# Squares of the staged input on GpSimd, a gap at a change of head, and the memory's projections woven into the first tile's

**Profile.** The page is one execution under the profiler, slowest core; times in us unless marked ns, Lnnn a source line. Parts: engine busy times, 40 slices in busy tenths (PEclk is TensorE's granted clock), DMA queues, the critical chain, the costliest instruction groups (busy, mean ns, idle before and its releaser), DMA issues.

```text
span 2673.1 us, 39954 instructions; the slowest of 8 cores (2645.0 to 2673.1 us)
## 1 busy us (share of the span) xinstructions
PE 2292.3 (86%) x10864; PEld 1029.8 (39%) x10864; DVE 1459.8 (55%) x2655; ACT 1482.6 (55%) x2554; POOL 731.3 (27%) x976
## 2 busy tenths in 40 slices
PE   3558888788888888989898899988999898999799
PEld 2223333243334433443343444434444343444233
DVE  3355676356746477365654466445564454552384
ACT  2335553256635566366764577645876357783452
POOL 1323353223322143122322133221332122321032
PEclk9779999899999999999999999999999999999899
DMA  8758789842256232752336423364233732225234
GB/s 165 148 134 182 158 181 200 239 124 93 97 167 198 72 103 80 229 138 79 102 110 203 126 80 97 107 209 123 78 98 96 205 112 80 87 71 182 79 115 137
DMA packets 120931, 353.01 MB, mean 132 GB/s; under 512 B 15984, under 2 KB 21872, under 8 KB 120176
## 3 DMA queue, kind: packets, MB, share of 16 engines
q0 software_dynamic: 70496, 254.87, 35.3%
q1 hardware_dynamic: 50224, 95.59, 12.2%
HBM read 334.18 MB, written 48.76 MB: 143 GB/s over the span
## 4 chain that ended last, share of the span: by engine, by line
PE 60%; DVE 12%; issue 9%; DMA 7%; ACT 6%; POOL 4%; DVEq 0%; SPq 0%; ACTq 0%; POOLq 0%
PE dd L541 24%; PE dd L880 8%; PE dd L842 7%; PE dd L822 6%; PE dd L662 4%; DMA kept_d<-WR 3%; PE dd L714 3%; DMA XS<-xT 2%; DVE SCR L1346 2%; POOL SCR L526 2%; DVE SCR L1402 1%; DVE HT L1182 1%; PE dd L827 1%; PE dd L617 1%; DVE SCR L1349 1%
## 5 line engine op out<-in xcount | busy, mean ns | idle before, releaser
L541 PE MATMUL dd<-HT,WR 128*128 128x512 bf16 (+1 forms) x3648 | 914.1, 388 | 60.5 <-DVE SCR L1351 24.3
L441 POOL DMA_DIRECT2D WR<-kept_d x448 | 249.9, 558 | 1206.9 <-PE dd L541 539.0
L541 PEld LDWEIGHTS dd<-HT,WR 128*128 128x128 bf16 x3648 | 355.2, 99 | 502.2 <-issue 131.9
L1094 ACT ACTIVATE PT<-dd 128x1024 bf16<-128x1024 f32 (+4 forms) x472 | 385.4, 825 | 180.3 <-PE dd L829 73.1
L1346 DVE SCALAR_TENSOR_TENSOR SCR<-dd,VEC,SCR 128x511 f32<-128x511 f32 x352 | 263.1, 747 | 292.6 <-ACT ZZ L1113 290.5
L1112 ACT ACTIVATE SCR<-dd,VEC 128x512 f32<-128x512 f32 x352 | 273.0, 776 | 176.3 <-PE dd L541 173.6
L880 PE MATMUL dd<-SCR,WR 128*128 128x512 bf16 x1408 | 345.6, 391 | 24.4 <-DMA WR<-w_dn 19.3
L526 POOL TENSOR_TENSOR SCR<-SCR 128x512 f32<-128x512 f32 x176 | 225.0, 1278 | 340.9 <-DVE SCR L1351 303.0
L822 PE MATMUL dd<-QTA,KR 80*128 80x512 bf16 x896 | 274.3, 389 | 14.9 <-ACT PT L1094 13.3
L1349 DVE SCALAR_TENSOR_TENSOR SCR<-dd,VEC,SCR 128x510 f32<-128x510 f32 x352 | 263.3, 748 | 37.4 <-DVE SCR L1346 0.9
L842 PE MATMUL dd<-PT,VA 128*128 128x512 bf16 x628 | 195.3, 393 | 59.8 <-DVE SCR L1397 55.6
(11 more groups left out here) (127 smaller groups left out, 2725.3 us busy)
## 6 DMA issues: line engine op xcount, KB each, us to landing
WR<-kept_d POOLq DMA_DIRECT2D x252, 512.0 KB, 3.9
WR<-kept_d POOLq DMA_DIRECT2D x112, 352.0 KB, 4.1
XS<-xT SPq DMA_DIRECT2D x128, 256.0 KB, 7.5
WR<-kept_d POOLq DMA_DIRECT2D x84, 256.0 KB, 3.6
kept_d<-WR POOLq DMA_DIRECT2D x36, 512.0 KB, 8.8
XT<-xT SPq DMA_DIRECT2D x64, 256.0 KB, 5.9
yT<-OST SPq DMA_DIRECT2D x64, 256.0 KB, 5.8
WR<-w_up POOLq DMA_DIRECT2D x22, 512.0 KB, 8.4
```

Source lines behind the costliest of these rows:

```text
L441: pool.dma_start(out=w_slot(n), in_=loads[n][0]).then_inc(ld_w[n % SLOTS], 16)
L541: mm = pe.matmul(PSB[bank][:, 0:cols], wt[:, k, cc * 128:(cc + 1) * 128], src[:, k, 0:cols], start=(k == 0), stop=(k == KC - 1))
L1094: act.activation(PT3[m % 3][:, q0:end], DD[m % 2][:, q0:end], AF.Exp, scale=0.125).then_inc(a_pt, 1)
```

**Starting point.**

| | before |
|---|---|
| median of 3 runs | 2672.07 us |
| lowest, highest | 2669.07, 2948.19 us |
| profiled execution: time | 2674.3 us |
| profiled execution: span of the slowest core | 2673.1 us |
| spans of the eight cores | 2645.0 to 2673.1 us |
| granted TensorE clock, mean by core | 0.952 to 0.959 |
| busy: TensorE / VectorE / ScalarE / GpSimd | 2292.3 / 1459.8 / 1482.6 / 731.3 us |
| share of the span | 86 / 55 / 55 / 27 % |
| chain of waits, by engine | TensorE 60%, VectorE 12%, issue 9%, DMA 7%, ScalarE 6%, GpSimd 4% |
| slices of 66.8 us, first four: TensorE busy, tenths | 3, 5, 5, 8 |
| the same: DMA engines busy, tenths | 8, 7, 5, 8 |
| the same: GB/s moved | 165, 148, 134, 182 |

**Computes.**

```python
h = _rms_norm(x, norm_mix_g[l])
proj = h @ w_in[l]                      # 512 pool columns, then q, k, v of 8 heads of 64
...
q = _rope(_rms_norm(q, q_norm_g[l]), pos)
k = _rope(_rms_norm(k, k_norm_g[l]), pos)
attn = _moba_attention(q, k, v)...      # own block of 256 keys, causal, and the best 3 earlier blocks
pool = _pool_mixer(u, pool_w[l], pool_scale[l])   # u = proj[..., :512]; windows 2, 4, 8, 16
x = x + jnp.concatenate([pool, attn], axis=-1) @ w_out[l]
h = _rms_norm(x, norm_xattn_g[l])
m = _rms_norm(mem, norm_mem_g[l])
x = x + _cross_attention(h, m, w_xq[l], w_xkv[l], xq_norm_g[l], xk_norm_g[l], w_xo[l])  # 4 heads of 256
h = _rms_norm(x, norm_ffn_g[l])
x = x + _conv_ffn(h, w_up[l], conv_w[l], conv_b[l], w_down[l])   # d_ff 2816, gate and val, conv of width 3
```

**Modification.** Five things change. `together` leaves a gap of two further places after the first unit of a new head and puts that unit's values matmul just before the scores three units later. The squares of the staged x and their sum over the eight chunks go from ScalarE and TensorE to GpSimd, two operations a chunk, beside every second gated product (before tile 1: every fourth piece); TensorE then adds over the partitions with a single matmul. The output projection no longer waits until the ring of the tile before is empty. The first tile squares and normalizes x from the residual's own copy, which is loaded first. The memory's norm and its projections go into the first tile's `middle`, in the places that the cross-attention has in later tiles, and their weights stand in the ring accordingly. `memory_norm`, `memory_keys` and `memory_values` on ScalarE and VectorE follow TensorE's order.

```diff
@@ -23,6 +23,7 @@
 EPS = 1e-6
 SLOTS = 5
 LEAD = 6
+HOLD = 2
 
 V_GMIX, V_GX, V_GMEM, V_GFFN, V_PSC, V_QG, V_KG, V_XQG, V_XKG, V_CW, V_CB, NV = 0, 8, 16, 24, 32, 36, 37, 38, 40, 42, 174, 218
 C_ID, C_ONES, C_BONES, C_TRI, C_ROT, NCB = 0, 128, 256, 384, 512, 640
@@ -78,13 +79,18 @@
     first_up = next((n for n, p in enumerate(pieces) if entries[p[0]][0] == "gate"), 0)
     last = next((n for n, p in enumerate(pieces) if entries[p[0]] == ("down", 5)), len(pieces))
     lead = LEAD if i >= 0 else 2
-    at = [first_up if m < lead else first_up + (m - lead + 1) * (last - first_up) // (len(units) - lead + 1)
-          for m in range(len(units))]
+    begins = [m for m, (_, h, kt) in enumerate(units) if kt == 0 and h]
+    room = [0] * lead + [1 + (m - 2 in begins) * HOLD for m in range(lead, len(units))]
+    at = [first_up + sum(room[:m + 1]) * (last - first_up) // (sum(room) + 1) for m in range(len(units))]
     order, later, sums, m, done = [], [], [], 0, -1
+    every = 4 if i < 0 else 0
 
     def unit(m):
+
+        if m >= 3 and m - 3 in begins:
+            values(m - 3)
         order.append(("scores", m))
-        if m >= 2:
+        if m >= 2 and m - 2 not in begins:
             values(m - 2)
 
     def values(m):
@@ -115,7 +121,7 @@
             order.append(later.pop(0))
         if sums:
             order.append(sums.pop(0))
-        if done >= 0 and not later and squares:
+        if every and squares and n % every == every - 1:
             order.append(("square", squares.pop(0)))
         if k1 == PIECES[kind][-1]:
             order.append(("empty", e))
@@ -125,6 +131,8 @@
                 order.append(("act", g - 1))
             if kind == "val":
                 order.append(("gated", g))
+                if g % 2 and squares:
+                    order.append(("square", squares.pop(0)))
             if (kind, g) == ("val", NC - 1):
                 order.append(("act", NC - 1))
     while m < len(units):
@@ -137,6 +145,8 @@
         values(m - 1)
     order += later
     order += [("square", c) for c in squares]
+    if a + 1 < NT:
+        order.append(("squares", 0))
     return units, entries, order
 
 
...
@@ -306,8 +317,6 @@
         cols = src.shape[1]
         loads.append((kept_d[kept[what], :, 0:cols] if again else src, done, count, place, stores[n % SLOTS]))
 
-    for j in range(8):
-        weight(("xkv", j), w_xkv[j], *((pe_mk, 2 * j + 2) if j < 4 else (pe_mv, 2 * (j - 4) + 2)))
     for i in range(-1, NT):
         a = i + 1
         if i >= 0:
@@ -316,11 +325,16 @@
         for n in range(8):
             if i >= 0 and n >= 4:
                 weight(("xq", i, n - 4), w_xq[n - 4], pe_xq, 8 * i + 2 * (n - 4) + 2)
+            if i < 0 and n >= 4:
+                weight(("xkv", n - 4), w_xkv[n - 4], pe_mk, 2 * (n - 4) + 2)
             if a < NT:
                 weight(("qk", a, n), w_qk[n], pe_qk, 8 * a + n + 1)
         if a < NT:
             for j in range(2):
                 weight(("v", a, j), w_v[j], pe_v, 8 * a + 4 * j + 4)
+        if i < 0:
+            for j in range(4):
+                weight(("xkv", 4 + j), w_xkv[4 + j], pe_mv, 2 * j + 2)
         if i >= 0:
             for j in range(4):
                 weight(("xo", i, j), w_xo[j], pe_xw, 8 * i + 2 * j + 2)
...
@@ -416,10 +428,7 @@
 
 
     def pool_program(pool):
-        pool.dma_start(out=CB[:], in_=cst_d).then_inc(ld_pool, 16)
-        pool.dma_start(out=PW[:], in_=pool_w).then_inc(ld_pool, 16)
-        for s in range(2):
-            pool.dma_start(out=KR[64:80, s, :], in_=oneh_d).then_inc(ld_pool, 16)
+        pool.dma_start(out=CB[:], in_=cst_d).then_inc(ld_cb, 16)
         own_n = [0]
 
         def own(ins):
...
@@ -469,6 +478,8 @@
             for n in range(4, 8):
                 if main:
                     refill("xq", i, n - 4)
+                else:
+                    refill("xkv", n - 4)
                 if ahead:
                     rope_add(a, n - 2)
                     refill("qk", a, n)
@@ -477,6 +488,9 @@
                 refill("v", a, 0)
                 rope_add(a, 7)
                 refill("v", a, 1)
+            if not main:
+                for j in range(4):
+                    refill("xkv", 4 + j)
             if main:
                 for j in range(4):
                     refill("xo", i, j)
...
@@ -503,10 +517,32 @@
                 else:
                     own(ins)
 
+        def square(a, c):
+
+            pool.wait_ge(ld_xs[c % 4], 16 * ((16 * (a - 1) + c) // 4 + 1))
+            x = XS[:, c % 4, :]
+            if c == 0:
+                pool.tensor_tensor(ACC[:], x, x, op=ALU.mult).then_inc(g_sq, 1)
+                return
+            own(pool.tensor_tensor(x, x, x, op=ALU.mult))
+            own_wait()
+            pool.wait_ge(g_sq, 8 * (a - 1) + c)
+            if c < 7:
+                pool.tensor_tensor(ACC[:], ACC[:], x, op=ALU.add).then_inc(g_sq, 1)
+                return
+            if a >= 2:
+                pool.wait_ge(pe_sx, 8 * (a - 1))
+            else:
+                pool.wait_ge(pe_s1, 8)
+            pool.tensor_tensor(SQX[:, 0, :], ACC[:], x, op=ALU.add).then_inc(g_sq, 1)
+
         for n in range(SLOTS):
             load(n)
-        for j in range(8):
-            refill("xkv", j)
+        for n in range(2):
+            store(n)
+        pool.dma_start(out=PW[:], in_=pool_w).then_inc(ld_pool, 16)
+        for s in range(2):
+            pool.dma_start(out=KR[64:80, s, :], in_=oneh_d).then_inc(ld_pool, 16)
         for i in range(-1, NT):
             a = i + 1
             middle(i)
@@ -526,10 +562,12 @@
                     pool.tensor_tensor(VL[m % 2], GA[m % 2], VL[m % 2], op=ALU.mult).then_inc(g_mul, 1)
                 elif what == "sum":
                     sums(i, *m)
+                elif what == "square":
+                    square(a + 1, m)
 
 
     def pe_program(pe):
-        pe.wait_ge(ld_pool, 16 * 4)
+        pe.wait_ge(ld_cb, 16)
 
         def weights(*key):
             n = first[key]
...
@@ -542,38 +580,40 @@
                                start=(k == 0), stop=(k == KC - 1))
             return mm
 
-        def memory():
+        def memory_squares():
             for c in range(KC):
                 pe.wait_ge(a_sm, c + 1)
-                pe.matmul(PSB[7][:, 0:256], ONES, SQM[:, c % 2, 0:256], start=(c == 0), stop=(c == 7)).then_inc(pe_sm, 1)
-            for j in range(4):
-                wt = weights("xkv", j)
-                if j == 0:
-                    pe.wait_ge(v_mh, 8)
-                if j >= 2:
-                    pe.wait_ge(v_mk, 2 * (j - 2) + 2)
-                for dc in range(2):
-                    project(3 * (j % 2) + dc, wt, dc, HT, cols=256).then_inc(pe_mk, 1)
-                for dc in range(2):
-                    pe.wait_ge(a_sm, 8 + 2 * j + dc + 1)
-                    pe.matmul(PSB[3 * (j % 2) + 2][:, 0:256], ONES, SQM[:, dc, 0:256], start=(dc == 0),
-                              stop=(dc == 1)).then_inc(pe_sm, 1)
+                pe.matmul(PSB[3][:, 0:256], ONES, SQM[:, c % 2, 0:256], start=(c == 0), stop=(c == 7)).then_inc(pe_sm, 1)
+
+        def memory_keys(hd):
+            wt = weights("xkv", hd)
+            if hd == 0:
+                pe.wait_ge(v_mh, 8)
+            if hd >= 2:
+                pe.wait_ge(v_mk, 2 * (hd - 2) + 2)
+            for dc in range(2):
+                project(2 * (hd % 2) + dc, wt, dc, HT, cols=256).then_inc(pe_mk, 1)
+
+        def memory_key_squares(hd):
+            pe.wait_ge(a_r2, 2 * hd + 7)
+            for dc in range(2):
+                pe.wait_ge(a_sm, 8 + 2 * hd + dc + 1)
+                pe.matmul(PSB[B_SQ][:, 0:256], ONES, SQM[:, dc, 0:256], start=(dc == 0), stop=(dc == 1)).then_inc(pe_sm, 1)
+
+        def memory_values():
             pe.wait_ge(v_mk, 8)
-            for j in range(4):
-                wt = weights("xkv", 4 + j)
-                for mt in range(2):
-                    g = 2 * j + mt
-                    if g >= 7:
-                        pe.wait_ge(v_mv, g - 6)
-                    for k in range(KC):
-                        mm = pe.matmul(PSB[g % 7][:, 0:256], HT[:, k, mt * 128:(mt + 1) * 128], wt[:, k, :],
-                                       start=(k == 0), stop=(k == 7))
-                    mm.then_inc(pe_mv, 1)
-            pe.wait_ge(v_mv, 8)
-
-        def first_norm(a, c):
-
-            pe.wait_ge(a_s1, 8 * a + c + 1)
+            for g in range(8):
+                wt = weights("xkv", 4 + g // 2) if g % 2 == 0 else wt
+                if g >= 4:
+                    pe.wait_ge(v_mv, g - 3)
+                for k in range(KC):
+                    mm = pe.matmul(PSB[g % 4][:, 0:256], HT[:, k, (g % 2) * 128:(g % 2 + 1) * 128], wt[:, k, :],
+                                   start=(k == 0), stop=(k == 7))
+                mm.then_inc(pe_mv, 1)
+
+        def first_norm(c):
+
+            pe.wait_ge(a_s1, c + 1)
```

(100 more changed lines are left out.)

4 lines of the change are left out of this document (1 added, 3 removed).

**Forecast.** TensorE was taken to bound the kernel, busy 2292.3 of 2673.1 us. The terms 45 + 22 + 20 - 12 + 6 + 22 summed to 103 us gained, so 2570 us, range 2525 to 2632.

**After the run.** New time over old: 0.992, so faster.

| | before | after |
|---|---|---|
| median | 2675.14 us (10 runs) | 2652.57 us (10 runs) |
| lowest | 2667.39 us | 2647.04 us |
| ratio to before, 95% interval | | 0.992 (0.990 to 0.9939) |
| profiled execution: time / span of the slowest core | 2674.3 / 2673.1 us | 2666.7 / 2665.7 us |
| granted TensorE clock, mean by core | 0.952 to 0.959 | 0.945 to 0.952 |

A forecast was written before the change was run, and what follows sets the result against it.

The forecast's parts named there:

- Head: Before the first tile's scores: starting projections near 31 us instead of 75.28 looks possible; weight loads and stores limit the gain to 22 us.
- Squares: Squares of the staged x, moved to GpSimd: 22 us of matmuls and 20 of waits gained, 12 us charged.
- 22 of matmuls: On TensorE, 49 of the 64 ones-matmuls go, at 0.452 us each: 22 us.
- 20 of waits: The ones-matmuls' waits for ScalarE are 34.7 us; some 9 in the head stay, and 20 of the rest go.
- 12 charged: Before tile 1, five of eight squares come after the last piece and TensorE waits for them: a 12 us loss.
- A share of 27% busy: GpSimd, given 134 us of squares and sums over seven tiles, was taken as an engine only 27% busy.
- Gap: At a change of head, holding back the first values matmul saves 45 us of 65.8 us waiting for VectorE's copy.
- Ring: The output projection's 8.9 us of waits for the last residual adds shrink: 6 us gained.
- The strongest way to the other side: GpSimd's squares delay gated products and weight issues, up-projections' 24.3 us of waits grow threefold, head gives nothing: about 2690 us.

**Why the prediction was wrong.**

The change took away what it aimed at and won 23 us in the head, yet the kernel gained only 22.6 us in all, a ratio to before of 0.992 (0.990 to 0.9939). **The main cause: in the stretches that weave feed-forward and attention, the freed time went into new waits. The squares on GpSimd cost as much as the matmuls and waits that they replaced (with them put back the ratio is 0.9915). And of the 53 to 57 us of waits for the copy at a change of head that went, about 42 came back as waits for the ring of the feed-forward and for the exponentials.** Point by point:

- **Head: forecast 22 us, right.** The first tile's scores begin at 103.59 us in place of 131.22 in the profiled cores; the median of the eight cores is 128.2 to 105.1 us. The reason given, that weight loads and their stores would pace the woven part, is borne out: in the chain that ended last, the stores of weights to HBM make up 37.5% of the first 106 us, and a weight load another 8.3%; ahead of them the memory's own load takes 26.7%.
- **Squares: forecast 30 us net (22 of matmuls, 20 of waits, 12 charged); measured none.** With the squares alone put back on ScalarE and TensorE, the kernel took 2654.13 us against 2652.57 (ratios 0.9915 and 0.992). This step failed in two terms, the charge above all: with GpSimd's squares cut to 8 of 512 columns the kernel took 2609.56 us (0.9751), so their time costs about 45 us, not 12. The 12 were right for the end of the stretch before tile 1 (an 11.0 us wait, 12.6 us of its length). Missing was the rest: GpSimd works through its list in order, a square and a sum (1.03 and 1.39 us) stood in front of the pooled sums, VectorE waited for those ahead of emptying the ring, and TensorE waited for the ring. A share of 27% busy said nothing about that. Moved behind the last pooled sums, the same squares took the kernel to 2634.65 us (0.9854), with the ring's waits of tiles 1 to 6 down to those of the 8-column squares (29.9 from 40.6 us). Of the 28 us that the 8-column squares gave back in the stretches of tiles 1 to 6, 11 are waits for the ring, 7 other waits, and the rest a shorter busy time of TensorE.

  The other term is the 22 us of matmuls. It took the length of a record, 0.452 us, for what a matmul costs, but records of neighbours overlap: the row of the projections had 3648 matmuls of 388 ns in 914.1 us of busy time, 0.25 us each. In core 0 before the change (start, length), the matmul behind a ones-matmul starts 0.22 us after it:

```profile
1424.09 0.38 PE L577 MATMUL dd<-SQX,CB 128*128 128x512 bf16 x1
1424.31 4.91 PE L880 MATMUL dd<-SCR,WR 128*128 128x512 bf16 x22
```

  The 56 ones-matmuls from tile 1's on add only 9 to 10 us to TensorE's busy time in the cores with complete records, so dropping 49 was worth about 8 us (an estimate from these), not 22.
- **Gap: forecast 45 us; measured 16** (2669.44 us without it, ratio 0.998), and about 10 where the squares' time is away (2617.60 against 2609.56 us, ratios 0.979 and 0.9751, with overlapping intervals). The mechanism was right, 55 us of waits for the copy in tiles 1 to 6 became 2; but the sum counted a wait removed as time gained (and a piece of four matmuls holds TensorE for about 0.9 us at 0.22 us each, not 1.6). With the gap, TensorE's waits for the ring rise by 20 us and those for the exponentials by 22 in the same stretches, whether the squares are there or not. TensorE runs ahead into the next thing that VectorE and ScalarE have to deliver: the copy, two reciprocals of 1.73 us and the mixing product stand in VectorE's list beside the emptying of the ring. No run took one of these away, so which of them holds the ring is not shown.
- **Ring: forecast 6 us; measured nothing.** With the wait for an empty ring put back alone the kernel took 2646.26 us (ratio 0.9897), its interval overlapping that of the change. An output projection that starts earlier waits for the second loading of x instead: VectorE's fifth norm waited 5.61 us for it in tile 4's middle (36.7 us over all tiles, 15.0 with the wait put back), and the middles of tiles 0 to 6 became 22 us longer, which the wait put back all but undoes (712.5 us, 709.9 before the change).
- **The clock, not in the forecast.** 49 ones-matmuls went, about 8 us by the estimate above, and yet TensorE's busy time stayed (2288.9 us before, 2290.4 after, mean of the six cores whose matmul records are complete): the matmuls ran at a lower granted clock (0.945 to 0.952 by core, 0.952 to 0.959 before). It shows most in the stretch of tile 0, here on core 1, before the change and then after it (start and end, length; busy us and count of TensorE, its weight loads, VectorE, ScalarE and GpSimd; mean granted clock, where 1.0 is the level of 2.4 GHz and 0.5 that of 1.2; DMA share, GB/s):

```profile
289.00:497.00 208.00, 161.16 (x726) 69.10 (x725) 126.65 (x207) 90.32 (x180) 83.72 (x119) 0.95 0.92 198
```
```profile
280.00:497.00 217.00, 169.13 (x720) 70.74 (x718) 127.78 (x206) 84.00 (x170) 100.91 (x132) 0.90 0.86 188
```

  TensorE is busy for 8 us longer with six matmuls fewer. Its waits for the ring there are 30.2 us, up to 7.5 at a time, after 10.9 and up to 2.7, and the clock was 0.90 after 0.95. With the squares on 8 columns the clock was 0.953 to 0.960 by core and TensorE 18 us less busy. That the waits brought the clock down is likely from this; no run held the waits and changed the clock alone.

The strongest way to the other side named the right mechanism (squares in front of gated products, the waits of 24.3 us growing threefold: they became 76.5), but the sum held only the 12 us charged for it, and the about 2690 us to which it led lie within the 2% that the forecast gave a chance of 0.2. The single parts do not add up to the 22.6 us: head 23 (read off the traces, not undone), squares 0, gap 16 and ring -6 make 33. The intervals of the runs are 8 to 21 us wide, and what is left stays open.

A rival for which the runs leave little room is that GpSimd slowed VectorE by working beside it: VectorE's two long operations on the ring took 747 and 748 ns before and after. Only operations with both inputs in SBUF show something: the two-column addition (L1412) 202 ns in place of 167, the activation's product (L1449) 694 in place of 689, about 13 us of VectorE's time in all. With the squares moved behind the pooled sums that addition still took 204 ns, and 162 with the 8-column squares, yet the ring's waits in tiles 1 to 6 were the same 29.9 us. The Trainium skill, "GPSIMD Engine Reference", section "Specifications", says that GpSimd shares its SBUF interfaces with VectorE, with contention for VectorE's instructions with two SBUF inputs; the 202 and 694 ns agree with that, and the size is small here. The weight issues in GpSimd's list were no great part either: TensorE waited 5.1 us for weights read back from HBM, after 1.5 before the change, and 11.6 for the down-projection's first reading, after 19.3.

**What to carry to other kernels.**

A wait that is removed is worth only what the next engine in line can deliver earlier: before counting it, ask which list (VectorE's, ScalarE's) the freed engine meets next. Work given to an engine with low busy share has to be placed by what stands behind it in that engine's list; here the same squares cost 18 us less at the other end of the feed-forward. Where the projections, copies and loads are chained through in-order lists, undo each part alone before adding up their gains.

**What the runs showed of the hardware.**

- At a granted clock of 1.0, matmuls in a stream, most of 512 columns, filled 0.21 us each (65 in 13.89 us of busy time, from 1432 to 1446 us on core 0 of the kernel before), though the record of one is 0.38 us long.
- GpSimd's product of a tile with itself took 1.031 us on 128 x 512 float32 and its sum of two tiles 1.388 us; on 8 columns they still took 0.204 and 0.289 us.
- TensorE's busy time did not fall with 49 matmuls fewer, while the granted clock, median of a die, went from 0.954 and 0.952 to 0.946 and 0.950; with GpSimd's squares cut short it was 0.957 and 0.958.
